# Expert weights laid on partitions by adjacent rows: 8 KB runs, and a gather of every eighth column

**Profile.** How to read it: one execution, slowest core, us unless ns; L and a number is a source line. 1 busy time by engine, 2 the same in 40 slices (tenths; PEclk the granted TensorE clock), 3 DMA queues, 4 the chain that set the end, 5 groups by cost and what they waited for, 6 DMA issues and landing times.

```text
span 1265.7 us, 18955 instructions
## 1 busy us (share of the span) xinstructions
PE 1187.2 (94%) x6820; PEld 504.1 (40%) x6821; DVE 375.8 (30%) x848; ACT 268.6 (21%) x465; POOL 34.0 (3%) x21
## 2 busy tenths in 40 slices
PE   6999888999999999999999989999999999999997
PEld 5577444343333433334333333333333333333343
DVE  2334763322323222323223222222222222232324
ACT  3123211122211222112121111111111111121143
POOL 0010341000000000000000000000000000000000
PEclk9999997999999999999999999999999999999989
DMA  9830515399889999895999999999999999899960
GB/s 341 313 133 1 178 58 206 112 380 409 329 331 410 410 409 410 314 410 209 385 410 409 409 410 410 409 409 410 410 409 409 410 410 409 306 410 410 410 239 33
DMA packets 115028, 420.49 MB, mean 332 GB/s; under 512 B 7943, under 2 KB 9256, under 8 KB 115016
## 3 DMA queue, kind: packets, MB, share of 16 engines
q1 hardware_dynamic: 115016, 420.32, 84.6%
HBM read 419.25 MB, written 1.05 MB: 332 GB/s over the span
## 4 chain that ended last, share of the span: by engine, by line
PE 74%; DMA 19%; DVE 4%; ACT 1%; issue 0%; POOL 0%; DVEq 0%; SPq 0%; ACTq 0%
PE bank L915 27%; DMA ring<-in_w_up 19%; PE bank L978 18%; PE bank L642 5%; PE bank L885 4%; PE bank L895 4%; PE bank L897 4%; PE bank L1015 2%; PE bank L957 1%; PE bank L966 1%; PE bank L636 1%; PE bank L802 1%; PE bank L936 1%; DVE shared L1182 1%; PE bank L789 1%; DVE shared L1180 1%
## 5 line engine op out<-in xcount | busy, mean ns | idle before, releaser
L915 PE MATMUL bank<-ring,shared 128*64 128x512 f32 x1792 | 404.9, 597 | 35.9 <-DMA ring<-in_w_up 20.0
L978 PE MATMUL bank<-ring,shared 128*64 128x512 f32 x1152 | 255.1, 595 | 0.0
L915 PEld LDWEIGHTS bank<-ring,shared 128*64 128x64 f32 x1792 | 123.7, 137 | 304.3 <-issue 206.3
L1328 DVE TENSOR_TENSOR shared<-shared 64x512 f32<-64x512 f32 x36 | 24.6, 683 | 412.9 <-ACT rw L580 412.9
L978 PEld LDWEIGHTS bank<-ring,shared 128*64 128x64 f32 x1152 | 79.8, 137 | 145.5 <-issue 143.7
L566 ACT ACTIVATE shared<-shared 128x512 f32<-128x512 f32 x36 | 22.7, 630 | 472.9 <-DVE shared L1314 472.9
L1314 DVE TENSOR_SCALAR shared<-bank 128x512 f32<-128x512 f32 x36 | 24.9, 692 | 324.5 <-PE bank L915 324.5
L915 PE MATMUL bank<-shared 128*64 128x512 f32 x512 | 114.8, 594 | 3.1 <-DMA shared<-in_w_up 3.1
L576 ACT ACTIVATE shared<-bank,shared 128x512 f32<-128x512 f32 x36 | 24.8, 688 | 236.9 <-PE bank L978 236.9
L642 PE MATMUL bank<-shared,ring 128*128 128x256 f32 x320 | 71.5, 382 | 1.0 <-ACT shared L425 1.0
L642 PEld LDWEIGHTS bank<-shared,ring 128*128 128x128 f32 x320 | 60.1, 190 | 12.9 <-issue 3.8
(11 more groups left out here) (249 smaller groups left out, 871.7 us busy)
## 6 DMA issues: line engine op xcount, KB each, us to landing
ring<-in_w_down SPq DMA_DIRECT2D x124, 1024.0 KB, 18.0
ring<-in_w_gate SPq DMA_DIRECT2D x94, 1024.0 KB, 16.6
ring<-in_w_up SPq DMA_DIRECT2D x94, 1024.0 KB, 18.2
shared<-in_w_gate SPq DMA_DIRECT2D x30, 1024.0 KB, 15.5
shared<-in_w_up SPq DMA_DIRECT2D x30, 1024.0 KB, 17.6
ring<-in_w_in SPq DMA_DIRECT2D x6, 2048.0 KB, 15.3
ring<-in_w_out SPq DMA_DIRECT2D x1, 4096.0 KB, 13.0
ring<-in_w_ple_gate SPq DMA_DIRECT2D x4, 1024.0 KB, 16.7
```

The lines of the kernel that those rows point to most:

```text
L915: m = pe.matmul(ps[bk][64 * hh:64 * hh + 64, :], xg[:, SLOTS * k:SLOTS * k + SLOTS], w[:, j, 512 * hh:512 * hh + 512], start=False, stop=k ...
L978: m = pe.matmul(ps[7][64 * hh:64 * hh + 64, :], actT[:, at:at + SLOTS], wslot[8 + c][:, j, 512 * hh:512 * hh + 512], start=k == 0, stop=k ...
L1328: dve.tensor_tensor(y[r, :], y[r, :], y_big[hh][r, :], ALU.subtract).then_inc(s["yr"], CHUNKS // 4)
```

**Timings so far.**

- time, median of 3: 1273.45 us (1268.32 to 1274.47)
- span of the profiled execution: 1265.7 us
- TensorE matmul busy: 1187.2 us (94%)
- VectorE, ScalarE busy: 375.8 us (30%), 268.6 us (21%)
- bytes moved, packets: 420.49 MB in 115,028 packets, 332 GB/s over the span
- TensorE waiting for expert weights, 300 to 1240 us: 39 us (20.0 up, 15.9 gate in the ring; 3.1 up in the spare slots)
- gate and up products (line 915), ring and spare slots: 404.9 + 114.8 us
- down products (line 978): 255.1 us
- gather products and loads (line 885): 64.8 and 61.2 us, 1776 each

**Computes.**

```python
def moe_ffn(h, router_w, router_b, w_gate, b_gate, w_up, b_up, w_down, b_down):
    ...
    def expert_block(args):
        e, idx = args
        xb = tok_pad[idx]                                   # the tokens routed to expert e
        g = jnp.minimum(xb @ w_gate[e] + b_gate[e], SWIGLU_LIMIT)
        u = jnp.clip(xb @ w_up[e] + b_up[e], -SWIGLU_LIMIT, SWIGLU_LIMIT)
        a = (u + 1.0) * (g * jax.nn.sigmoid(SWIGLU_ALPHA * g))
        return a @ w_down[e] + b_down[e]
    ...
```

**Change tried.** Before, partition p of a chunk holds rows p and 128 + p of the chunk's 256, two runs of 4 KB each. After, for the down weights, it holds the chunk's rows 2p and 2p + 1, one run of 8 KB, and the runs of the partitions follow each other. For gate and up, partition p holds rows 8p to 8p + 7 of the whole matrix, and chunk c is rows 8p + 2c and 8p + 2c + 1: a run of 8 KB, the runs of neighbouring partitions 32 KB apart. So the gather takes columns k, k + 8, k + 16, ... of the tokens (bf16, 16 bytes apart) as its stationary operand where it took 128 adjacent ones, and the transposes of the activations take every second column (float32, 8 bytes apart).

```diff
         def expert_rows(w, ex, c):
 
-            return w[0, ex, 256 * c:256 * c + 256].rearrange("(j p) n -> p j n", p=P)
+            if w is a["w_down"]:
+                return w[0, ex, 256 * c:256 * c + 256].rearrange("(p j) n -> p j n", j=2)
+            return w[0, ex].rearrange("(p k) n -> p k n", k=KD)[:, 2 * c:2 * c + 2]
 
         def next_expert_rows(w, ex, c):
 
-            return w[0, 1:NE][bass.ds(ex, 1), 256 * c:256 * c + 256].rearrange("a (j p) n -> p (a j) n", p=P)
+            if w is a["w_down"]:
+                return w[0, 1:NE][bass.ds(ex, 1), 256 * c:256 * c + 256].rearrange("a (p j) n -> p (a j) n", j=2)
+            return w[0, 1:NE][bass.ds(ex, 1)].rearrange("a (p k) n -> p (a k) n", k=KD)[:, 2 * c:2 * c + 2]
...
                         for n in range(PARTS):
-                            m = pe.matmul(ps[6][:, SLOTS * k:SLOTS * k + SLOTS], tok3[n][:, i, P * k:P * k + P],
+                            m = pe.matmul(ps[6][:, SLOTS * k:SLOTS * k + SLOTS], tok3[n][:, i, k:D:KD],
                                           sel[:, i], start=i + n == 0, stop=i * n == (TI - 1) * (PARTS - 1))
...
                             for j in range(4):
-                                m = pe.transpose(ps[5][:, P * j:P * j + P], act[:, P * j:P * j + P], ident)
+                                m = pe.transpose(ps[5][:, P * j:P * j + P], act[:, 256 * (j // 2) + j % 2:256 * (j // 2) + 256:2],
+                                                 ident)
```

**Forecast.** In the expert-block loop, transfers and TensorE were taken to set the pace in turns. Faster transfers were to take 13 us off and a slower gather to add 4 us: 9 us off, 1264 us, range 1246 to 1300.

**Outcome.** Run time went up by 1.4%.

The changed kernel takes 1288.87 us (median of 4 runs, 1287.72 to 1293.03) against 1270.95 us (1268.32 to 1274.47): the ratio is 1.0141, with a 95% interval from 1.0109 to 1.0172. It is slower, by about 18 us or 1.4%.

A forecast was written before the change was run, and what follows sets the result against it.

The forecast's parts named there:

- The transfers: Expert-block loop where transfers set the pace: 8 KB runs give 3%, 0.9 us per expert, some 14 experts, 13 us off.
- a line that gave 455 GB/s for runs of 8 KB: Weight transfers: going on from 2 KB runs at 341 GB/s and 410 later, 8 KB gives at most 455 GB/s.
- The sign of a slower gather where transfers bind, and where they do not: Gather in expert blocks: slowdown hides in the wait where transfers bind, adds in full in the other 22 blocks.
- the other 22 or so blocks: Expert blocks where transfers do not bind; a slower gather adds in full there, 0.2 us per block, 4 us.
- The size of the gather's growth: Gather's 48 loads and products per block: a guessed 4 ns more per load, 0.2 us per block, 4 us.
- the sum: Whole kernel: 13 us off from transfers against 4 us added by the gather, 9 us off, 1264 us.
- The bound that was given for the other side: Gather: strided loads at 0.13 us add 4.6 us per block, time near 1400 us; slower had chance 0.30.

**Why the prediction was wrong.**

The measured time, 1288.87 us, lies inside the range that was given, 1246 to 1300 us. But the change was forecast to gain 9 us, and it loses 18.

**The main cause.** The gather copies a block's 64 tokens out of the 256 by matrix products, with the tokens as the stationary operand. The changed kernel is slower because these loads, each with its product, follow each other every 60 ns instead of every 29 when the 128 bf16 columns of a load lie 16 bytes apart. There are 48 of them in each of 36 blocks, so a block that waits for nothing takes 27.84 us instead of 26.29. With that gather alone, and nothing else changed, the kernel took 1299.31 us against 1273.54; with the new layout of the weights and the old gather it took 1261.43 us. The faster transfers are real, and smaller than what the gather takes.

**The transfers: the size came out, the reason for it did not.** The prediction took 3% more rate, 0.9 us per expert, for some 14 experts, 13 us in all. Full rate went from 410 to 422 GB/s, blocks held by transfers from 30.72 to 29.83 us, 13 blocks were held before, and the layout alone gained 12 us. But the 3% was cut down from a line that gave 455 GB/s for runs of 8 KB, because packets might stay at 4 KB. They did not: their number fell from 115,028 to 67,412, and 8 KB runs still gave no more than 422 GB/s. That the size was met is luck.

**The sign of a slower gather where transfers bind, and where they do not: right.** A slower gather was to hide in the waits for weights and to count in full in the other 22 or so blocks. In the profiled loop, 21 intervals between block starts have no wait in either kernel and grow by 1.55 us each, 33 us. Five blocks that the transfers held are held no longer and take 12 us less in all; eight are still held and take 8 us less. The first block adds 2 us, and 15 us are left.

**The size of the gather's growth: wrong, and this step decided.** The prediction guessed 4 ns more per load, 0.2 us per block, with no row behind it. It measured 31 ns per load, 1.47 us per block (27.76 against 26.29 us with the new gather alone). The transposes of the activations, whose columns went to 8 bytes apart and which the sum left out, added 0.09 us (26.38 against 26.29 us with the new layout alone). With 1.55 us in place of 0.2 the same sum gives 22 x 1.55 - 13 = 21 us, 1294 us, near the 1288.87 measured. The bound that was given for the other side, 0.13 us per load and 1400 us, was too high, but it was the right term to fear.

**Which distance costs.** With four steps in one kernel, loads followed each other every 29 ns with 4 bytes between columns, every 33 ns with 8 and every 60 ns with 16. The Trainium skill's page "SBUF — State Buffer", in the section "Door 1: The DMA port swizzle", says that SBUF reads at full bandwidth when consecutive accesses hit the same 16-byte line at least twice. The bf16 loads agree nearly: 8 bytes apart is two columns to a line and 33 ns, 16 bytes apart is one and 60 ns. The float32 transposes, two columns to a line as well, still lengthened the block by about 0.1 us, so there the agreement is not complete. The runs show the time of a load, not the memory's lines themselves.

**How the waits were read.** The list of waits gave 39 us for weights, yet the block starts show more: 976.3 us less 35 x 26.29 us leaves 56 us in the kernel before, and 991.4 less 35 x 27.84 leaves 17 us after (1.5 of them in the first block, at a lower clock), where the list has 10.4. A held chunk shows eight products as 1.94 us and a wait of 0.63 us, but in a row without waits eight products take 1.74 us (64 in 13.90 us). The end of the last product, which is modelled and overlaps, hides some 0.2 us of each wait.

**What to carry to other kernels.**

When a layout is changed to lengthen the runs of a transfer, ask what step it puts into the operand on the other side of the product, and price that step with a small run before the sum is made: here 8 KB runs gave 3% of the transfer rate, and a stationary operand with its columns 16 bytes apart took 60 ns per load instead of 29. Here the gain could be had with a smaller step: two adjacent rows to a partition within each chunk gave the same 8 KB runs with columns 4 bytes apart, and the kernel took 1256.24 us against 1273.54, a ratio of 0.9875 (0.9844 to 0.9906). Where two limits alternate, read the pace of each from the starts of equal pieces of work (26.29 and 30.72 us per block here); the list of waits gives less than the slack.

**What the runs showed of the hardware that was not expected.**

- A stationary operand of 128 bf16 columns loads every 29 ns with columns 2 or 4 bytes apart, every 33 ns with 8 and every 60 ns with 16: nearly all of the growth comes with the last doubling. A single load lasts 98, 98, 118 and 161 ns.
- Runs of 8 KB move at 422 GB/s and runs of 4 KB at 410, and it makes no difference (29.83 us per held block both ways) whether the gate and up runs follow each other or lie 32 KB apart.
- Ahead of the loop the granted clock falls to its lower level (1.2 of 2.4 GHz). In the kernel before it is 0.91 of full from 180 to 190 us, where TensorE pauses and is busy for 7.31 of 10 us, 0.50 from 190 to 200 us, and 1.00 again from 220 us. In the changed kernel it is 0.50 from 200 to 220 us and 0.83 from 220 to 230. The later the clock came back, the later the first block started, at 208.9 to 217.9 us in the six profiled executions.
